# A decoder layer on eight cores: the last weight slab half split, the mixing result turned a slab sooner, one block's gates inside the next projection

## The diff under test

1. **The end.** Slab 170 is split like any other. Of slab 171 the first half (two of its four blocks of 512 columns) is split, by a copy and a subtraction of half a slab, and only the second half is multiplied raw. It is loaded in two DMAs of half a slab, with one semaphore each. PE does the two slabs in one piece, `rows_end`: high parts of 170, high parts of the first half of 171, low part of 170, low part of that half, raw half. `hid_w` shrinks from eight to two blocks. The product by the final gain is put one turn of the loop earlier on DVE, behind the last subtraction.
2. **The turn.** For the recurrent half of `w_out` the turn, the gain, the rounding and the remainder are put one slab after the group's last instead of two, on PE, DVE and ACT. For `w_up` they stay at two.
3. **The gates.** `gates(2)` moves from behind slab 14 into `xr(3)`, after the first five of its sixteen k steps (20 matmuls).
4. **The places.** h moves to the first part of `x_lo`. Its load moves on SP from ahead of slab 32 to ahead of slab 39, behind the wait for the first quarter of `xr(7)`. The place that h and `FROM_X` gave up becomes a third attention place: slab 34 takes it, after `o_ready`, slabs 35 to 38 each wait for the slab that one slab earlier waited for, and from slab 39 on the waits are the ones before.

```
-GATES_AFTER = [0, 0, 4] + [2] * (NB - 3)
+GATES_AFTER = [0, 0, 0] + [2] * (NB - 3)
-RING, FROM_ATT, FROM_X, ONCE, FROM_REC, FROM_GEL, FROM_O = 9, 2, 1, 4, 2, 1, 1
+RING, FROM_ATT, ONCE, FROM_REC, FROM_GEL, FROM_O = 9, 3, 4, 2, 1, 1
-S_FROM_X = S_ATT - 1 + RING + FROM_ATT
-S_ONCE = S_FROM_X + FROM_X
+S_ONCE = S_ATT - 1 + RING + FROM_ATT
-X_AFTER = {S_FROM_X + i: a for i, a in enumerate((1, 1, 2, 2, 3))}
+ONCE_AFTER = {S_ONCE + i: a for i, a in enumerate((1, 2, 2, 3))}
-WHOLE = ENDS + (S_ATT + 3, S_ATT + 6)
+WHOLE = (S_ATT + 3, S_ATT + 6)
...
+    h = sb("h", [D_MODEL], F32, reg_x + X_BYTES)
...
                 sp.wait_ge(kv_stored, 32)
-                sp.dma_start(h[0:OWN, :], x_own).then_inc(h_landed, 16)
-            elif s in X_AFTER:
-                sp.wait_ge(x_used, X_AFTER[s])
+            elif s in ONCE_AFTER:
+                sp.wait_ge(x_used, ONCE_AFTER[s])
+                if s == S_ONCE:
+                    sp.dma_start(h[0:OWN, :], x_own).then_inc(h_landed, 16)
...
+            if s == SLABS - 1:
+                sp.dma_start(w_raw[PLACE[s]][:, 0:W_HALF], weights[s, :, 0:W_HALF]).then_inc(end_landed, 16)
+                sp.dma_start(w_raw[PLACE[s]][:, W_HALF:], weights[s, :, W_HALF:]).then_inc(slab_landed[PLACE[s]], 16)
+                return
...
+                        if w is hi and n == 3 and k == KS:
+                            gates(2)
...
+        def rows_end(bank):
+            a, b = SLABS - 2, SLABS - 1
+            def passes(s, js, lower):
+                w = w_lo[PLACE[s]] if lower else w_hi[hi_at(s)]
+                k0 = GROUP_OF[s][1] * KS
+                for j in js:
+                    for x in (hid_hi,) if lower else (hid_hi, hid_lo):
+                        ins = nc.tensor.matmul(ps[0:OWN, bank, :], x[:, k0 + j, :], w[:, j * CB:(j + 1) * CB],
+                                               start=False, stop=False)
+                return ins
+            pe.wait_ge(hi_ready, nth_split(a))
+            passes(a, range(KS), False)
+            pe.wait_ge(hi_end, 1)
+            passes(b, range(KS // 2), False)
+            pe.wait_ge(lo_ready, nth_split(a))
+            passes(a, range(KS), True).then_inc(slab_used, 1)
+            pe.wait_ge(lo_end, 1)
+            passes(b, range(KS // 2), True)
+            pe.wait_ge(hid_w_ready, 1)
+            pe.wait_ge(slab_landed[PLACE[b]], 16 * (TURN[b] + 1))
+            for j in range(KS // 2, KS):
+                ins = nc.tensor.matmul(ps[0:OWN, bank, :], hid_w[:, j - KS // 2, :], w_raw[PLACE[b]][:, j * CB:(j + 1) * CB],
+                                       start=False, stop=j == KS - 1)
+            ins.then_inc(slab_used, 1)
...
-            g = GROUP_OF[s - 2][0] if s > S_ATT + 1 else None
-            if g is not None and s - 2 == last_slab(g) and GROUPS[g][0] == "rec":
+            g, i = GROUP_OF[s - 1] if s > S_ATT else (None, None)
+            if g is not None and s - 1 == last_slab(g) and GROUPS[g][0] == "rec":
                 j = g - G_REC
                 pe.wait_ge(res_out, g - G_ATT + 1)
...
+        def high_end():
+            s, c = SLABS - 1, slice(0, W_HALF)
+            act.wait_ge(end_landed, 16)
+            act.wait_ge(hi_used, SPLIT_UP_TO[s - HI_RING])
+            act.wait_ge(lo_ready, nth_split(hi_before(s)))
+            A(w_hi[hi_at(s)][:, c], w_raw[PLACE[s]][:, c], ACT.Copy).then_inc(hi_end, 1)
...
-            for back, task in ((0, "evacuated"), (2, "turned")):
+            for back, task in ((0, "evacuated"), (1, "turned"), (2, "turned")):
...
+        def low_end():
+            s, c = SLABS - 1, slice(0, W_HALF)
+            dve.wait_ge(hi_end, 1)
+            v.tensor_tensor(w_lo[PLACE[s]][:, c], w_raw[PLACE[s]][:, c], w_hi[hi_at(s)][:, c].bitcast(F32), ALU.subtract)\
+                .then_inc(lo_end, 1)
...
-            for back, task in ((0, "evacuate"), (2, "gain"), (0, "low"), (2, "turned")):
+            for back, task in ((0, "evacuate"), (1, "gain"), (0, "low"), (1, "turned"), (2, "turned")):
...
-            if s == SLABS - 2:
+            if s == SLABS - HI_RING:
                 dve.wait_ge(gain_landed, 16)
```

More of the change, by code:

```diff
@@ L96 @@
 SLABS = S_DOWN + N_OUT * HT // KS
-RING, FROM_ATT, FROM_X, ONCE, FROM_REC, FROM_GEL, FROM_O = 9, 2, 1, 4, 2, 1, 1
-PLACES = RING + FROM_ATT + FROM_X + ONCE + FROM_REC + FROM_GEL + FROM_O
+RING, FROM_ATT, ONCE, FROM_REC, FROM_GEL, FROM_O = 9, 3, 4, 2, 1, 1
+PLACES = RING + FROM_ATT + ONCE + FROM_REC + FROM_GEL + FROM_O
 S_FROM_ATT = X_SLAB[5] + 2 + RING
-S_FROM_X = S_ATT - 1 + RING + FROM_ATT
-S_ONCE = S_FROM_X + FROM_X
-S_FROM_REC = S_ATT + 7 + RING + FROM_ATT + FROM_X + ONCE
+S_ONCE = S_ATT - 1 + RING + FROM_ATT
+S_FROM_REC = S_ATT + 7 + RING + FROM_ATT + ONCE
 S_FROM_GEL = S_FROM_REC + FROM_REC
@@ L109 @@
 JOINS = {S_FROM_ATT + i: RING + i for i in range(FROM_ATT)}
-JOINS.update({S_FROM_X + i: RING + FROM_ATT + i for i in range(FROM_X + ONCE)})
-JOINS.update({S_FROM_REC + i: RING + FROM_ATT + FROM_X + ONCE + i for i in range(FROM_REC + FROM_GEL + FROM_O)})
-X_AFTER = {S_FROM_X + i: a for i, a in enumerate((1, 1, 2, 2, 3))}
-IS_ONCE = range(RING + FROM_ATT + FROM_X, RING + FROM_ATT + FROM_X + ONCE)
+JOINS.update({S_ONCE + i: RING + FROM_ATT + i for i in range(ONCE)})
+JOINS.update({S_FROM_REC + i: RING + FROM_ATT + ONCE + i for i in range(FROM_REC + FROM_GEL + FROM_O)})
+ONCE_AFTER = {S_ONCE + i: a for i, a in enumerate((1, 2, 2, 3))}
+IS_ONCE = range(RING + FROM_ATT, RING + FROM_ATT + ONCE)
 HI_RING = 3
@@ L128 @@
 W_FIRST = KS * P
+W_HALF = SLAB // 2
 SQ = 4
@@ L284, in hymba_core @@
     u_f = others("u_f", [2, KS, OWN])
-    hid_w = sb("hid_w", [2 * KS, OWN], F32, reg_x + HID_BYTES + 4 * (2 * KT * OWN + 2 * CB))
+    hid_w = sb("hid_w", [KS // 2, OWN], F32, reg_x + HID_BYTES + 4 * (2 * KT * OWN + 2 * CB))
     reg_rec = reg_x + X_BYTES + GROUP + HID_BYTES
@@ L302, in hymba_core @@
                      + KV * 4 * P + 2 * ROWS_S)
-    ATT_BYTES = max(ATT_BYTES, FROM_ATT * SLAB * 4 + D_MODEL * 4)
+    ATT_BYTES = max(ATT_BYTES, FROM_ATT * SLAB * 4)
     R_BYTES = FROM_REC * SLAB * 4 - REC_BYTES
@@ L377, in hymba_core @@
     o_lo = sb("o_lo", [HEADS, OWN], F32R, reg_o + 3 * O_BYTES)
-    place_at += [reg_t + i * SLAB * 4 for i in range(FROM_ATT)] + x_at + [reg_r + i * SLAB * 4 for i in range(FROM_REC)]
+    place_at += [reg_t + i * SLAB * 4 for i in range(FROM_ATT)] + once_at + [reg_r + i * SLAB * 4 for i in range(FROM_REC)]
     place_at += [reg_q, reg_o]
@@ L424, in hymba_core @@
     r_ready, hid_w_ready = sem("r_ready"), sem("hid_w_ready")
+    end_landed, hi_end, lo_end = sem("end_landed"), sem("hi_end"), sem("lo_end")
     hid_squared, hid_turned, hid_hi_ready, hid_lo_ready = sem("hid_squared"), sem("hid_turned"), sem("hid_hi_ready"), sem("hid_lo_ready")
@@ L635, in kv_first, with rows_whole @@
             ins.then_inc(slab_used, 1)
-        def rows_whole(s, k0, bank, x, first, last):
+        def rows_whole(s, k0, bank, x):
             pe.wait_ge(slab_landed[PLACE[s]], 16 * (TURN[s] + 1))
@@ L641, in rows_whole @@
                 ins = nc.tensor.matmul(ps[0:OWN, bank, :], x[:, k0 + j, :], w_raw[PLACE[s]][:, j * CB:(j + 1) * CB],
-                                       start=first and j == 0, stop=last and j == KS - 1)
+                                       start=k0 + j == 0, stop=k0 + j == HEADS - 1)
+            ins.then_inc(slab_used, 1)
[22 more added lines that the diff above has]
+                                       start=False, stop=j == KS - 1)
             ins.then_inc(slab_used, 1)
@@ L669, in slab @@
                 if s in WHOLE:
-                    rows_whole(s, k0, bank, gained_f, first, last)
+                    rows_whole(s, k0, bank, gained_f)
                     return
@@ L675, in slab @@
                 outs = [(bank, u_hi, u_lo, 0, OWN)]
[L676 to L679, removed]
             else:
                 pe.wait_ge(hid_lo_ready, i + 1)
+                if s >= SLABS - 2:
+                    if s == SLABS - 2:
+                        pe.wait_ge(hid_lo_ready, i + 2)
+                        rows_end(bank)
+                    return
                 outs = [(bank, hid_hi, hid_lo, 0, OWN)]
@@ L835, in _ @@
                     attention(n)
-                if n > 1 and s == GATES_SLAB[n]:
+                if n > 2 and s == GATES_SLAB[n]:
                     gates(n)
@@ L863, in _ @@
                 turn_rows(h[:, j * CB:(j + 1) * CB], turn_bank(j)).then_inc(h_turned, 1)
+            g = GROUP_OF[s - 2][0] if s > S_ATT + 1 else None
             if g is not None and s - 2 == last_slab(g) and GROUPS[g][0] == "up":
@@ L877, in high @@
         def high(s):
-            if s >= SLABS or s in WHOLE:
+            if s == SLABS - 1:
+                high_end()
+            if s >= SLABS - 1 or s in WHOLE:
                 return
@@ L1096, in _ @@
                 name = GROUPS[g][0]
-                if s - back != last_slab(g):
+                if s - back != last_slab(g) or task == "turned" and (back == 2) != (name == "up"):
```

(11 more changed lines are left out.)

4 lines of the change are left out of this document (1 added, 3 removed).

## What the kernel has to compute

```
u   = rmsnorm(x, g_mix);  z = u @ w_in          # columns: q 1024 | k 256 | v 256 | xr 1024 | gr 1024
att = sliding-window attention (128 keys, sinks, relative bias)            # 1024 wide
xc  = causal conv, width 4, of xr;  gates = tanh forms of xc @ w_gate_a, xc @ w_gate_x   # 8 blocks of 128
hr  = linear recurrence over time with decay from the first gate           # per channel
rec = hr * gelu(gr)
h   = x + concat(rmsnorm(att), rmsnorm(rec)) @ w_out       # w_out: 2048 x 2048
hid = relu(rmsnorm(h) @ w_up) ** 2                         # w_up: 2048 x 8192
h   = h + hid @ w_down                                     # w_down: 8192 x 2048
y   = rmsnorm(h, final_norm_g)
```

## The kernel as it stood

| what | value |
|---|---|
| median of 3 runs | 633.68 us (631.66 to 635.54) |
| the profiled execution | 632.4 us; slowest core's span 630.3 us |
| spans of the eight cores | 626.5 to 630.3 us |
| mean granted TensorE clock, per core | 0.993 to 0.996 |
| busy share of the slowest core | PE 97%, DVE 82%, ACT 69% |
| read from device memory | 188.27 MB, 302 GB/s over the span |

### Its profile

The page is one execution under the profiler, slowest core; times in us unless marked ns, Lnnn a source line. Parts: engine busy times, 40 slices in busy tenths (PEclk is TensorE's granted clock), DMA queues, the critical chain, the costliest instruction groups (busy, mean ns, idle before and its releaser), DMA issues.

```text
span 630.3 us, 7751 instructions; the slowest of 8 cores (626.5 to 630.3 us)
## 1 busy us (share of the span) xinstructions
PE 614.4 (97%) x3075; PEld 417.6 (66%) x3075; DVE 514.5 (82%) x507; ACT 435.8 (69%) x377; POOL 0.2 (0%) x4
## 2 busy tenths in 40 slices
PE   9999999999999999799999999999999999999994
PEld 8789696898789656466666666666666666666451
DVE  4788679886768799998898888988888888868772
ACT  3886678668377766677777777877767667656551
POOL 0000000000000000000000000000000000000000
PEclk9999999999899999999999999999999999999999
DMA  8998959935678999999999999999999999999992
GB/s 201 319 314 251 312 144 301 338 103 200 197 257 294 329 336 333 351 342 330 337 338 337 349 332 340 328 341 338 347 320 345 332 346 343 337 327 338 333 346 73
DMA packets 30232, 190.34 MB, mean 302 GB/s; under 512 B 3716, under 2 KB 6508, under 8 KB 8164
## 3 DMA queue, kind: packets, MB, share of 16 engines
q1 hardware_dynamic: 29248, 188.80, 90.3%
q10 hardware_dynamic: 948, 1.04, 0.7%
HBM read 188.27 MB, written 1.80 MB: 302 GB/s over the span
## 4 chain that ended last, share of the span: by engine, by line
PE 78%; DVE 8%; DMA 7%; ACT 3%; issue 3%; SPq 0%; DVEq 0%; ACTq 0%
PE ps L616 57%; PE ps L589 12%; DMA w_raw<-weights 7%; DVE w_lo L1150 5%; PE ps L708 2%; PE ps L631 2%; PE ps L558 1%; ACT w_hi L884 1%; PE ps L641 1%; PE ps L745 1%; DVE h L1433 1%; DVE xp L1282 0%; DVE xc L1256 0%; DVE u_f L1440 0%; DVE u_lo L1446 0%
## 5 line engine op out<-in xcount | busy, mean ns | idle before, releaser
L1150 DVE TENSOR_TENSOR w_lo<-w_raw,w_hi 128x2048 fp32r<-128x2048 f32 x167 | 381.5, 2289 | 63.4 <-ACT w_hi L884 62.8
L884 ACT ACTIVATE w_hi<-w_raw 128x2048 fp32r<-128x2048 f32 x167 | 318.2, 1914 | 97.3 <-PE ps L616 52.9
L616 PE MATMUL ps<-w_hi,u_hi 128*72 128x512 f32 x256 | 101.5, 396 | 3.6 <-DVE u_lo L1446 3.6
L616 PE MATMUL ps<-w_hi,u_lo 128*72 128x512 f32 x256 | 100.2, 392 | 0.0
L616 PE MATMUL ps<-w_hi,hid_lo 128*72 128x512 f32 x248 | 97.5, 393 | 0.0
L616 PE MATMUL ps<-w_hi,hid_hi 128*72 128x512 f32 x248 | 97.3, 393 | 0.1
L616 PE MATMUL ps<-w_lo,u_hi 128*72 128x512 f32 x256 | 69.5, 393 | 0.0
L616 PE MATMUL ps<-w_lo,hid_hi 128*72 128x512 f32 x248 | 67.7, 395 | 0.8 <-DVE w_lo L1150 0.6
L616 PEld LDWEIGHTS ps<-w_hi,u_hi 128*72 128x72 f32 x256 | 36.2, 141 | 25.5 <-DVE u_lo L1446 4.2
L616 PEld LDWEIGHTS ps<-w_lo,u_hi 128*72 128x72 f32 x256 | 36.2, 142 | 22.9
L616 PEld LDWEIGHTS ps<-w_lo,hid_hi 128*72 128x72 f32 x248 | 34.1, 141 | 25.5 <-DVE w_lo L1150 5.4
(11 more groups left out here) (233 smaller groups left out, 594.2 us busy)
## 6 DMA issues: line engine op xcount, KB each, us to landing
w_raw<-weights SPq DMA_DIRECT2D x171, 1024.0 KB, 20.2
x_raw<-x_t SPq DMA_DIRECT2D x8, 536.0 KB, 15.2
w_raw<-weights SPq DMA_DIRECT2D x1, 768.0 KB, 14.2
gate_w<-w_gates ACTq DMA_DIRECT2D x6, 128.0 KB, 6.5
h<-x_own SPq DMA_DIRECT2D x1, 576.0 KB
gain<-g_fin SPq DMA_DIRECT2D x1, 576.0 KB
gy_dram<-gy SPq DMA_DIRECT2D x1, 512.0 KB
bias_p<-gy_dram SPq DMA_DIRECT2D x8, 48.0 KB
```

The costliest lines, as they stand in the source:

```text
L616: ins = nc.tensor.matmul(ps[0:t1 - t0, bank, :], x[:, k0 + j, t0:t1], w[:, j * CB:(j + 1) * CB], start=first and j == 0 and w is wh and x ...
L884: A(w_hi[hi_at(s)][:, :], w_raw[PLACE[s]][:, :], ACT.Copy).then_inc(hi_ready, 1)
L1150: v.tensor_tensor(w_lo[p][:, :], w_raw[p][:, :], w_hi[hi_at(s)][:, :].bitcast(F32), ALU.subtract).then_inc(lo_ready, 1)
```

## Measured

Change in run time: -0.53%.

The changed kernel takes 629.38 us in the median (629.04 to 630.47), the kernel before, run beside it, 633.46; the ratio of the means is 0.9947 [0.9925, 0.9969], which is 3.4 us less (2.0 to 4.8). Two more sets of runs gave 0.9951 [0.9930, 0.9972] and 0.9954 [0.9939, 0.9968]. The forecast was 631.0, within 1%.

A forecast was written before the change was run, and what follows sets the result against it. The prediction took the saturated DMA stream from about 200 us, with its tail, as the bound. Stream 1.0 + 3.12 - 2.2 = 1.9 us plus tail 0.75 made 2.65 us off the median 633.68: 631.0 us, range 628.0 to 634.4.

The forecast's parts named there:

- What bounds the kernel: From about 200 us the saturated DMA stream's start, bytes and tail set the end, not PE's work before 540 us.
- Gates of block 2: gates(2) inside xr(3): PE gains 1.4 us, of which 1.0 reaches the first quarter of xr(7); bounds 0 to 1.4.
- One slab out, h in: At the stream's start: one slab fewer saves 3.12 us, h's load costs 2.2 (1.76 to 3.3).
- The sooner turn: Recurrent half of w_out: w_up's fourth slab gets its remainder 2.2 us sooner, worth nothing at the end.
- The last two slabs: Slabs 170 and 171: PE ends 1.0 us sooner, the last sum starts 0.75 us sooner (0.2 to 1.0).
- The sum: Whole kernel: 1.9 us from the stream plus 0.75 us at the tail, 2.65 us sooner.
- Only the tail: Rival, chance 0.15: later conv takes back PE's gain, h costs its upper bound; stream -0.2, tail 0.75, time 633.1 us.
- Lockstep: Rival, chance 0.08: sooner turns make PE wait for DVE's sums, slab 47 ends 6.0 us later; time 635.3 us.
- Half loads pay twice: Rival, chance 0.05: halves of slab 171 each pay a lone load's extra, landing 2.7 us later; time 633.8 us.
- More than that: Rival, chance 0.08: core 7's low-clock stretch before xr(7) goes, stream starts another 1.3 us sooner; time 629.5 us.

The follow-up runs named there:

- the split loads: Changed kernel with h loaded as 64 and 8 rows and the final gain's load split in three; mean time 630.26 us, mean span difference 0.00 (0.15).
- the turn back: Changed kernel with only the turn for the recurrent half of w_out put back to two slabs; mean time 630.71 us, mean span +0.57 (0.18).

## Afterwards

### Why the prediction was nearly right, step by step

*What bounds the kernel.* Right, and the best-founded step: 99 us less of PE's work change nothing (-0.10, 0.20), 4 MB less in the stream give 3.9 us, and PE is the next bound just behind it.

*Gates of block 2.* Right in kind, 1.0 forecast, 0.74 on PE and 0.69 at the end. What was mis-sized is the part handed on: 0.66 of the 1.4, not 0.4. The 0.53 before gates(3) shows most of it, where I had reckoned with slack at each of two steps and carried the upper end. The start of the stream moved less than that in the profiles: the first load behind the first quarter of `xr(7)` goes out at 193.09 on the mean of three profiles of the changed kernel, at 193.32 in that of the kernel before. Six of those 24 cores, and one of the eight before, had the stretch of low clock at 166; whether the change brings it on more often is not shown.

*One slab out, h in.* 0.9 forecast (3.12 - 2.2), 1.13 (0.20) measured; h costs 2.0. By the Trainium skill's rule (DMA: Bandwidth & Descriptors, Why a DMA increments its semaphore by 16 and not by 1) h should cost an estimated 2.34, and 0.8 would be left. The trace agrees with the 12 engines: on h's semaphore stand twelve landings, from 199.71 to 200.75 in core 5, and 24 where h is loaded as 64 and 8 rows. What that costs the stream is open: 2.0 stands a little nearer to plain bytes (1.76), but at 0.2 of error on either side it tells neither apart, and the split loads did not settle it.

*The sooner turn.* This step failed. I called it worth 0, because slab 63 in core 7 landed 9.4 us after its issue, 3.6 above a lone slab. Core 7 was the one core that was late for another reason, the stretch at 166, and it did not have the stretch at 266. On the mean of the cores slab 63's load took 7.8 us before, and 6.9 with the turn back in the changed kernel, in one core 6.0, where a lone slab takes 5.8: no queue is left. So the turn is worth 0.57 (0.18) and not 0 in a kernel whose stream starts sooner: the idle DMA time between 262 and 280 was 0.22 us before (share 0.988 on the mean), is 0.74 with the turn back, and 0 now. The four parts, each undone alone, add up to 0.57 + 0.69 + 1.13 + 0.09 = 2.5, against 2.0 for all together. An overlap of 0.74 - 0.22 = 0.5 through this idle time would fit, but the difference has an error of 0.4, so this is not shown.

*The last two slabs.* Right in what bounds the sum (the gain's landing, products that end where it starts), but mis-sized: 0.75 forecast, 0.1 to 0.35 measured. The gap between products and sum was as I had it: 0.74 in core 7, 0.84 on the mean of the cores before, 0.08 after. What failed is the landing of the gain, which I had keep its distance to slab 169. It kept its distance to the last landing (products 2.18 us behind it before, 2.05 to 2.34 after), but that went from 7.60 to about 8.0 us behind slab 169 and took 0.4 back, near the end that I had given 0.2 for.

*The sum.* 2.65 forecast. The slowest core's span is 2.7 lower in the profiles, its time 3.0 lower on the mean of the runs (632.73 to 629.75), the mean span 2.0. The misses offset each other by luck: the turn for the tail, h for the gates. On the mean span, the steadier measure, the sum was 0.65 too large. The 631.0 lay high mostly through the median that it started from: 633.68 of three runs, where 67 later runs of the kernel before have 632.53.

*The rivals.* Only the tail: no, the tail is the least of the parts. Lockstep: hardly. The first turn does hold PE, for 1.45 us in every core, but the waits of 1.30 and 2.21 us for `u_lo` are gone, and the fourth `u_lo` comes 2.3 us sooner. Half loads pay twice: the last landing is not 2.7 us later but 0.4, and whether the halves cause that is open. The Trainium skill's rule of 1 MiB and more (DMA: Bandwidth & Descriptors, Bandwidth) bites little at most on halves that queue behind others. Its fit of 2.0 us for a DMA, on which the prediction drew, is of DMAs that GpSimd issues; here SP issues them. More than that, through the stretch on core 7: it did not go, two more cores had it.

### What to carry to other kernels

Where loads run far ahead, the chain of waits goes through whoever released a buffer, however early that was. Before believing it, look at the DMA share of each stretch: at 1.00, only bytes, the start of the stream and its tail count, and how far the next engine is behind tells what more can be gained. Take the slack of a queue from all cores, as issue to landing against that of a lone load, and for the stream as it will be after the other parts of the change, since a gain in one place uses up slack in another.

### What the runs showed of the hardware

Neighbouring cores seem to share the rate of the stream. From slab 50's landing to slab 169's, a core takes 367.5 to 372.9 us in 13 profiles. Cores 0 and 1, 2 and 3, 4 and 5, 6 and 7 differ from each other by 0.61 us on the mean, cores of different pairs by 1.25, and from run to run three of these pairs move together (correlation 0.77 to 0.87; cores 6 and 7 only 0.32). The Trainium skill has it that the two cores of a pair share about 716 GB/s of device memory (HBM Reference, Specifications). The 336 GB/s of one core, twice, are 672, below that figure and near it. So a full stream's rate does not seem to be a property of one core's kernel alone, and differences of 0.5 us need many runs.

TensorE's clock: waits of 1.30 and 2.21 us for `u_lo` were followed by 3.4 us at a granted clock of 0.50 in five of eight cores before and in six with the turn back, though all eight had the waits, and in none once the waits were gone; a single wait of 1.45 us near 240 us was followed by none. In the version with less PE work, stretches of 0.50 came up between 475 and 532 us in six cores, at no cost, since PE was not the bound there.
